# Moving the operand sums of a seven-product feed-forward from the down stage into the up stage

## The diff under test

The sums and their high and low parts are now listed together and run beside the four up tiles of group 0, one item every 4 steps: VectorE runs the four sums at steps 5, 9, 13 and 17 and the four low parts at steps 21, 25, 29 and after step 32; ScalarE runs the four high parts at steps 5, 9, 13 and 17. Before, the sums ran at steps 8, 15, 22 and 29 of the up tiles, and the high and low parts at steps 15, 30, 45 and 60 of the eight down tiles that follow. TensorE gets the same empty list, so that its walk stays aligned.

```diff
             def ff(F, first, begun, whole):                # VectorE
                 for g in range(4):
                     if F and g == 0:
-                        w.beside.append(spaced([lambda m=m: x_sum(2 * F - 2, m) for m in (1, 3, 2, 4)], 7))
+                        w.beside.append(spaced([*(lambda m=m: x_sum(2 * F - 2, m) for m in (1, 3, 2, 4)),
+                                                *(lambda m=m: x_sum_low(F, m) for m in (1, 3, 2, 4))], 4))
                         w.pace = 1.0
                     for j in range(begun if g == 0 else 0, 0 if F and g else 8):
                         w.gemm("P", 8, nothing, ev_up(F, g, j))
...
-                    if F and g == 0:
-                        w.beside.append(spaced([lambda m=m: x_sum_low(F, m) for m in (1, 3, 2, 4)], 14))
                     for j in range(whole if g == 3 else 8):
...
-                    if F and g == 0:
-                        w.finish()
...
             def ff(F, begun, whole):                       # ScalarE
                 for g in range(4):
                     if F and g == 0:
-                        w.beside.append(spaced([nothing] * 4, 7))
+                        w.beside.append(spaced([*(lambda m=m: x_sum_high(F, m) for m in (1, 3, 2, 4)), *[nothing] * 4], 4))
                         w.pace = 1.0
...
-                    if F and g == 0:
-                        w.beside.append(spaced([lambda m=m: x_sum_high(F, m) for m in (1, 3, 2, 4)], 14))
...
-                    if F and g == 0:
-                        w.finish()
```

More of the change, by code:

```diff
@@ L955, in ff @@
                     if F and g == 0:
-                        w.beside.append(spaced([nothing] * 4, 7))
+                        w.beside.append(spaced([nothing] * 8, 4))
                         w.pace = 1.0
@@ L963, in ff @@
                         w.quad("P", product(F, g, p), produced(F, g, p))
-                    if F and g == 0:
-                        w.beside.append(spaced([nothing] * 4, 14))
                     for j in range(whole if g == 3 else 8):
```

## What the kernel has to compute

```python
def hybrid_layer(x, w_in, w_out, w_ff1, w_ff2, ln1_g, ln1_b, ln2_g, ln2_b, b_forget, ret_gn_g, gamma):
    ...
    x = layernorm(DEEPNORM_ALPHA * x + mix, ln1_g, ln1_b)

    hid = jnp.square(jax.nn.relu(jnp.einsum('bsd,df->bsf', x, w_ff1)))
    ff = jnp.einsum('bsf,fd->bsd', hid, w_ff2)
    return layernorm(DEEPNORM_ALPHA * x + ff, ln2_g, ln2_b)
```

## Where the time went without the edit

| what | value |
|---|---|
| median time (lowest to highest of 3) | 2061.97 us (2061.48 to 2062.17) |
| time of the profiled execution | 2061.97 us |
| its span | 2060.2 us |
| mean granted TensorE clock | 0.998 |
| TensorE matmul busy (PE) | 2032.7 us, 99% |
| VectorE busy (DVE) | 1239.5 us, 60% |
| ScalarE busy (ACT) | 977.2 us, 47% |
| GpSimd busy (POOL) | 298.2 us, 14% |

### Its profile

The page is one execution under the profiler, slowest core; times in us unless marked ns, Lnnn a source line. Parts: engine busy times, 40 slices in busy tenths (PEclk is TensorE's granted clock), DMA queues, the critical chain, the costliest instruction groups (busy, mean ns, idle before and its releaser), DMA issues. The chain is left out here.

```text
span 2060.2 us, 26680 instructions
## 1 busy us (share of the span) xinstructions
PE 2032.7 (99%) x10608; PEld 1717.6 (83%) x10608; DVE 1239.5 (60%) x1978; ACT 977.2 (47%) x1606; POOL 298.2 (14%) x279
## 2 busy tenths in 40 slices
PE   9999999999999999999999999999999999999997
PEld 6888788888888888888778899898888788899896
DVE  6664666565443434477577575567676577566576
ACT  5664344334232322366357363454566357364363
POOL 0010000000000000255000234130354000323220
PEclk9999999999999999999999999999999999999999
DMA  7332223333323332533332242332533332242331
GB/s 243 97 108 63 82 62 95 131 103 103 122 85 100 103 101 63 160 113 93 118 103 75 90 131 59 118 109 77 164 108 92 105 98 94 69 143 62 123 103 42
DMA packets 201528, 211.51 MB, mean 103 GB/s; under 512 B 7803, under 2 KB 181115, under 8 KB 201404
## 3 DMA queue, kind: packets, MB, share of 16 engines
q1 hardware_dynamic: 194544, 194.13, 30.2%
q0 software_dynamic: 6352, 15.24, 2.9%
q10 hardware_dynamic: 508, 0.43, 0.1%
HBM read 194.55 MB, written 8.95 MB: 99 GB/s over the span
## 5 line engine op out<-in xcount | busy, mean ns | idle before, releaser
L678 PE MATMUL ps<-Phi,wh 128*128 128x512 f32 (+1 forms) x992 | 393.3, 396 | 5.0 <-DVE x_fvv L1347 1.7
L681 PE MATMUL ps<-Phi,wl 128*128 128x512 f32 (+1 forms) x992 | 372.6, 376 | 0.6 <-DVE wl L1261 0.6
L679 PE MATMUL ps<-Plo,wh 128*128 128x512 f32 (+1 forms) x992 | 371.8, 375 | 0.0
L1261 DVE TENSOR_TENSOR wl<-stage,wh 128x1024 fp32r<-128x1024 f32 (+1 forms) x246 | 307.3, 1256 | 64.6 <-ACT wh L2096 45.9
L2096 ACT ACTIVATE wh<-stage 128x1024 fp32r<-128x1024 f32 (+3 forms) x249 | 251.1, 1019 | 92.4 <-PE ps L681 76.1
L678 PE MATMUL ps<-Qhi,wh 128*128 128x512 f32 (+1 forms) x664 | 253.0, 381 | 0.7 <-DVE Qlo L1280 0.7
L679 PE MATMUL ps<-Qlo,wh 128*128 128x512 f32 (+1 forms) x664 | 251.5, 379 | 0.0
L681 PE MATMUL ps<-Qhi,wl 128*128 128x512 f32 (+1 forms) x664 | 251.5, 379 | 0.0
L678 PEld LDWEIGHTS ps<-Phi,wh 128*128 128x128 f32 x992 | 187.3, 189 | 46.4 <-issue 12.7
L681 PEld LDWEIGHTS ps<-Phi,wl 128*128 128x128 f32 x992 | 186.7, 188 | 35.9 <-DVE wl L1261 1.0
L679 PEld LDWEIGHTS ps<-Plo,wh 128*128 128x128 f32 x992 | 187.3, 189 | 31.8 <-issue 4.1
(11 more groups left out here) (351 smaller groups left out, 4081.6 us busy)
## 6 DMA issues: line engine op xcount, KB each, us to landing
stage<-in_w_ff SPq DMA_DIRECT2D x64, 1024.0 KB, 5.3
stage<-in_w_in SPq DMA_DIRECT2D x39, 1024.0 KB, 5.3
stage<-in_w_up SPq DMA_DIRECT2D x16, 1024.0 KB, 5.4
stage<-in_w_down SPq DMA_DIRECT2D x16, 1024.0 KB, 5.1
stage<-in_w_in SPq DMA_DIRECT2D x30, 512.0 KB, 4.7
stage<-in_w_out SPq DMA_DIRECT2D x12, 1024.0 KB, 5.1
stage<-in_w_bg SPq DMA_DIRECT2D x4, 1024.0 KB, 5.0
vrev<-H SPq DMA_DIRECT2D x2, 2048.0 KB, 13.8
```

Source lines behind the costliest of these rows:

```text
L678: e.matmul(o, hi[:, k, cs_], hi_x[:, kx, tok], start=k == 0, stop=False)
L679: e.matmul(o, hi[:, k, cs_], lo_x[:, kx, tok], start=False, stop=False)
L681: t = e.matmul(o, lo[:, k, cs_], hi_x[:, kx, tok], start=False, stop=k == nk - 1)
L1261: t = e.tensor_tensor(lo, src, hi.bitcast(F32), ALU.subtract)
```

## Timing with the edit

New time over old: 1.0064, so slower.

The changed kernel takes 2075.11 us (median of 4 runs, 2074.20 to 2076.59) against 2061.82 us for the kernel before, timed beside it: 13.3 us more, a ratio of 1.0064 with a 95% interval of 1.0051 to 1.0078. It is slower. The range given, 2065.5 to 2073.0 us, does not hold it.

The account below looks back on a forecast made before the run. The prediction took TensorE to bound the kernel, so the change could only add a wait: 2 x 4.3 = 8.6 us on top of 2062 us, forecast as 2070.5 us, likely between 2065.5 and 2073.0 us.

Parts of the forecast that it names:

- That nothing can be gained: Both layers around the change: TensorE is busy throughout at full clock, so emptying the down stage saves nothing; chance of faster 0.03.
- The mutual wait: Up tiles: high parts ahead of relus wait for sums queued on VectorE behind work waiting for ScalarE; relus 3.5 to 7.3 us late.
- The size of the wait: Last step of the first down tile: `Qlo` 7 ends near 1145.4, needed at 1141.1, so TensorE waits 4.3 us per layer.
- what follows the wait: TensorE after the wait, both layers: a full TensorE gives nothing back; no cost beyond the waits of 8.6 us was counted.

## Afterwards

### Why the prediction had the cause right and the size too small

The main cause of the 13.3 us: at the end of the up tiles VectorE and ScalarE wait for each other, the `Qlo` of the last hidden tile comes too late, TensorE idles 4.4 us in layer 1 and 4.5 us in layer 2 at the first down tile, and after each wait its next nine matmuls take 1.7 us longer because its clock is lowered after standing idle.

The terms: the change runs four sums (VectorE), their high parts (ScalarE) and their low parts (VectorE) beside the last four hidden tiles of group 0, the up tiles. For each up tile ScalarE makes relu, square and `Qhi`, and VectorE then `Qlo`; the output tiles that follow, the down tiles, read the `Qlo` one after another.

- That nothing can be gained. The prediction said that TensorE was busy the whole time around the change, so that work taken out of the down stage frees nothing on the path. Right: with all sums, high and low parts beside the up tiles, but the high parts placed late enough that TensorE did not wait, the kernel took 2061.81 us, a ratio of 0.9997 (0.9988 to 1.0007) to the kernel before.

- The mutual wait. The prediction said that each high part stands ahead of a relu on ScalarE and waits for a sum, while that sum stands on VectorE behind a `Qlo` and a weight part that wait for ScalarE. Right, and this is the cause rather than the amount of work: with the four high parts 8 steps (one tile) later on ScalarE, and the same twelve parts beside the same four tiles, the loss was gone. The early sums alone, with high and low parts back beside the down tiles, cost nothing either (2062.42 us). With the low parts alone put back into the down stage most of it stayed: 2070.01 us, 7.9 us over the kernel before. The Trainium skill, "PSUM — Partial Sum Buffer", section "Engine vs sequencer instructions", states that the queues of ScalarE, VectorE and GpSimd are strictly first in, first out. The trace agrees: ScalarE idled 2.68 us ahead of a high part, until 1123.04 us, while a relu stood behind it whose tile TensorE had ended near 1120.5 us.

- The size of the wait. The prediction followed both queues: relus 3.5, 5.5 and 7.3 us late, the last `Qlo`, behind two low parts, done near 1145.4 us, and a wait of 4.3 us per layer, 8.6 us for both. Measured in layer 1, in a trace that was 0.3 us later already at the first sum: relus 3.5, 5.5 and 7.5 us late beyond those 0.3 us, the last `Qlo` done at 1145.82 us; and waits of 4.4 and 4.5 us, together 8.9 us. Right, but for one part: in layer 1 the wait fell into two, 0.8 us for the `Qlo` before the last, which the prediction did not have, and 3.6 us for the last.

- The step that failed: what follows the wait. The prediction charged the waits alone and left all matmuls behind them at the full clock that the trace before showed there, so that the cost of a lowered clock stood at nothing in its sum. In the changed kernel the granted clock fell to 0.50 behind both waits, and nine matmuls took 3.75 us instead of 2.04 us, 1.7 us per layer and 3.4 us in all. This was tested: with 15 matmuls run in place of the idle time, the awaited `Qlo` no earlier, the granted clock stayed at 1.00 and the kernel took 2070.97 us, 8.9 us over the kernel before, which is the two waits. So the 2070.5 us of the prediction is the time of a kernel that waits as long but keeps TensorE running. The Trainium skill, "TensorE: Matmul & The Clock Gate", section "What's actually happening", states that the gate grants 1.2 or 2.4 GHz by how busy TensorE has been of late. The runs agree: starts are 0.43 us apart at one level and 0.23 us at the other, and the matmuls in place of the idle time kept the higher one.

- What remains. Waits and clock make 12.3 of the 13.2 us by which the profiled span grew. The rest, 0.9 us, is open: waits elsewhere moved both ways by up to 0.7 us, and why was not tried.

### What to carry to other kernels

Where engines run in program order, an item moved ahead of another that is due sooner should have its input ready at that place: check what each early item waits for, and what the engine it waits for is waiting for in its turn; busy shares show nothing of this. Giving the consumer one tile more of distance removed the whole loss here, with the same work in the same stage. And a wait of the engine that bounds the kernel is to be priced with what comes behind it: here 4.4 us of idle TensorE cost 6.1 us.

### What the runs showed of the hardware that was not expected

The clock of TensorE fell behind waits of a few microseconds in a kernel that had run at a granted clock of 1.00 until then: in layer 1 after a wait of 3.6 us (and a shorter one of 0.8 us ahead of it), in layer 2 after a single one of 4.5 us. It fell after TensorE had begun again: the granted clock was 1.00 until 1146.0 us, with the wait over at 1145.87, and from 1764.0 us it was 0.50, with the wait over at 1763.85. With the low parts put back, waits of 0.8 and 2.0 us close together were followed by the lower clock in layer 1, and one wait of 2.6 us in layer 2 was not: the idle time alone, 2.8 against 2.6 us, hardly tells the two apart. Nor need it be the same in every execution: five executions of that one kernel took 2068.26 to 2071.78 us, at mean granted clocks from 0.998 down to 0.995. The 3.5 us between them is about what the lowered clock cost in two layers of the changed kernel (3.4 us); that it fell in neither layer of the one and in both of the other is an inference, as neither was traced. What decides it is left open.

The low parts took 1.22 us each beside the up tiles. In their old places beside the down tiles four of the eight took 2.3 us, and just these four began while GpSimd was adding weights: the one at 1155.40 us within a GpSimd instruction that ran from 1154.30 to 1156.63 us, those at 1177.16, 1766.70 and 1788.45 us likewise. Each ended 1.1 us after that instruction did. A weight part of the same size on VectorE that began at 1154.26 us, just ahead of the GpSimd instruction, took 1.23 us. It looks as if the low part stood still until GpSimd was done; that was not tested, and it was off the path.
